# Selected keys put into the logits' buffer by Pool for each DSA head, in place of a mask matmul on TensorE

### What is the reference?

```python
def block(args):                       # one block of 128 queries
    ...
    score = jnp.where(key_pos[None, None, :] <= t[None, :, None], score, NEG)
    _, idx = lax.top_k(score, k_sel)
    c_sel = jax.vmap(lambda cb, ib: cb[ib])(c_kv, idx)
    dist = t[None, :, None] - idx
    bias = jnp.moveaxis(rel_bias[t5_bucket(dist)], -1, 2)
    logits = (jnp.einsum('bqhc,bqkc->bqhk', ql, c_sel).astype(jnp.float32) * (HEAD_DIM ** -0.5)
              + bias.astype(jnp.float32))
    logits = jnp.where((dist >= 0)[:, :, None, :], logits, NEG)
    p = jax.nn.softmax(logits, axis=-1).astype(c_kv.dtype)
    return jnp.einsum('bqhk,bqkc->bqhc', p, c_sel)
```

### What was edited?

`nident`, `drop` and the mask matmuls go. DVE turns `score` in place into 0 for a taken key and -1e30 for another. Pool adds the causal mask once to the last 128 columns of `bias` (layer 1 only), and for each DSA head writes `bias + score` into the slot of `lg` that will hold the head's logits (`addend`, two operations, 128 x 128 and 128 x 256); from the fifth head on it waits for the exponential of the head four before. `maxima` reads that in place of `bias` and waits for it. Pool's order becomes: two more of the `scale` operations (numbers 4 and 5), the mask on `bias` (layer 1), addends of heads 0 and 1, `scale` 6 and 7, addends of heads 2 and 3, and then the `share` operations, with two addends after those of heads 1 and 3; the two operations that put the mask on `decay` come two heads later.

```diff
+            def addend(l, h):
...
+                s = h % 4
+                if h >= 4:
+                    pool.wait_ge(pr_out, l * 2 * NH + (h - 3))
+                for at, m in ((slice(0, P), P), (slice(P, S3), S)):
+                    t = nc.gpsimd.tensor_tensor(lg[:, s, at], bias[:, h, S - m:S], score[:, at], ALU.add)
+                t.then_inc(addend_out, 1)
...
-                scale(l, 4, NWIDE)
+                scale(l, 4, 6)
+                if l == 0:
+                    pool.wait_ge(bias_in, 16)
+                    pool.wait_ge(const_in, 16)
+                    nc.gpsimd.tensor_tensor(bias[:, :, P:S], bias[:, :, P:S],
+                                            cmask[:, P:S].unsqueeze(1).to_broadcast([P, NH, P]), ALU.add
+                                            ).then_inc(bias_set, 1)
+                    pool.wait_ge(bias_set, 1)
+                pool.wait_ge(drop_out, l + 1)
+                addend(l, 0)
+                addend(l, 1)
+                scale(l, 6, NWIDE)
+                addend(l, 2)
+                addend(l, 3)
                 for hh in range(2 * NH):
                     share(l, hh)
-                    if hh == 1:
+                    if hh in (1, 3):
+                        addend(l, hh + 3)
+                        addend(l, hh + 4)
+                    if hh == 3:
                         pool.wait_ge(decay_in, (l + 1) * 16)
...
-                    if hh in (1, 3):
-                        nc.gpsimd.tensor_tensor(decay[:, :, (hh - 1) * P:hh * P], decay[:, :, hh // 2 * P + P:hh // 2 * P + S],
+                    if hh in (3, 5):
+                        at = (hh - 3) // 2
+                        nc.gpsimd.tensor_tensor(decay[:, :, 2 * at * P:(2 * at + 1) * P], decay[:, :, (at + 1) * P:(at + 2) * P],
...
                     for i in range(2):
-                        if g == 0:
-
-                            nc.tensor.matmul(ps[:, LOGB + i, 0:S3], nident[:], drop[:], start=True, stop=True)
-                    for i in range(2):
                         rows = slice(HD * i, HD * i + HD)
                         nc.tensor.matmul(ps[:, LOGB + i, 0:P], feat[rows, q, 0:P], feat[rows, key, 0:P],
-                                         start=g == 1, stop=True, skip_group_check=True)
+                                         start=True, stop=True)
...
-                pe.wait_ge(drop_out, l + 1)
                 pe.wait_ge(relu_out, l * NH + NH)
...
+                    if g == 0:
+                        dve.wait_ge(addend_out, l * NH + h + 1)
...
-                        add = bias[:, h, S - n:S] if g == 0 else decay[:, h, at]
+                        add = lg[:, s, at] if g == 0 else decay[:, h, at]
...
-                nc.vector.scalar_tensor_tensor(out=drop[:], in0=score[:], scalar=TAKEN, in1=noncausal,
-                                               op0=ALU.not_equal, op1=ALU.max).then_inc(drop_out, 1)
+                nc.vector.tensor_scalar(score[:], score[:], TAKEN, NEG, ALU.not_equal, ALU.mult).then_inc(drop_out, 1)
```

More of the change, by code:

```diff
@@ L114, in trunk @@
         cst = sb("cst", [P, NC])
-        nident = sb("nident", [P, P], BF16)
         bias = sb("bias", [P, NH, S])
@@ L139, in trunk @@
         top8 = sb("top8", [P, NB, 8])
-        drop = sb("drop", [P, S3], BF16)
         lg = sb("lg", [P, 4, S3])
@@ L194, in trunk @@
         table_out, bias_in, out_done = sems("table_out bias_in out_done")
-        half_set, nident_set, rb_set, tab_mm, tab_sb = sems(
-            "half_set nident_set rb_set tab_mm tab_sb")
+        half_set, rb_set, tab_mm, tab_sb = sems(
+            "half_set rb_set tab_mm tab_sb")
         hi_front, hi_back = sems("hi_front hi_back")
@@ L215, in trunk @@
         idx_mm, relu_out, score_out, top_step, drop_out = sems("idx_mm relu_out score_out top_step drop_out")
+        bias_set, addend_out = sems("bias_set addend_out")
         va_mm, va_out, vf_mm, vf_out = sems("va_mm va_out vf_mm vf_out")
@@ L342, in _ @@
                 split_front(l, 5, 1)
-                scale(l, 4, NWIDE)
+                scale(l, 4, 6)
[12 more added lines that the diff above has]
+                addend(l, 3)
                 for hh in range(2 * NH):
                     share(l, hh)
-                    if hh == 1:
+                    if hh in (1, 3):
+                        addend(l, hh + 3)
+                        addend(l, hh + 4)
+                    if hh == 3:
                         pool.wait_ge(decay_in, (l + 1) * 16)
-                        pool.wait_ge(const_in, 16)
-                    if hh in (1, 3):
-                        nc.gpsimd.tensor_tensor(decay[:, :, (hh - 1) * P:hh * P], decay[:, :, hh // 2 * P + P:hh // 2 * P + S],
+                    if hh in (3, 5):
+                        at = (hh - 3) // 2
+                        nc.gpsimd.tensor_tensor(decay[:, :, 2 * at * P:(2 * at + 1) * P], decay[:, :, (at + 1) * P:(at + 2) * P],
                                                 cmask[:, P:S].unsqueeze(1).to_broadcast([P, NH, P]), ALU.add
@@ L863, in logits @@
                         nc.tensor.matmul(ps[:, LOGB + i, P:S3], feat[rows, q, P:S], feat[rows, key, :],
-                                         start=g == 1, stop=True, skip_group_check=True).then_inc(qk_mm, 1)
+                                         start=True, stop=True).then_inc(qk_mm, 1)
                 def turn(hh):
@@ L1344, in mix @@
                 back(6)
-                dve.wait_ge(bias_in, 16)
                 for p in range(NPAIR + 2):
@@ L1397, in _ @@
             dve.wait_ge(id_in, 16)
-            nc.vector.tensor_scalar(nident[:], ident, NEG, None, ALU.mult).then_inc(nident_set, 1)
             for b in range(NB):
```

### What did one profiled run look like?

One profiled execution on the slowest core, in us unless ns is written; L12 is line 12 of the kernel. 1 busy time (PEld: TensorE's weight loads), 2 busy tenths in 40 slices (PEclk: granted clock), 3 DMA queues, 4 the chain that ended last, 5 costly groups with the idle time before them and its releaser, 6 DMA issues.

```text
span 1003.3 us, 16520 instructions
## 1 busy us (share of the span) xinstructions
PE 992.9 (99%) x5650; PEld 844.2 (84%) x5650; DVE 755.8 (75%) x1504; ACT 540.0 (54%) x978; POOL 134.2 (13%) x152
## 2 busy tenths in 40 slices
PE   9999999999999999999999999999999999999997
PEld 8888888888878888888888888889887788888885
DVE  6887777678667887777788777777786688777775
ACT  5555555566565555555555555555755555555553
POOL 1000000018761000000000000000197500000001
PEclk9999999999999999999999999999999999999999
DMA  8665555765534665555536555554563446555541
GB/s 297 205 205 188 187 187 188 251 225 173 208 106 151 218 196 188 188 188 188 189 128 212 191 187 189 187 187 148 185 210 131 167 150 223 191 188 188 188 146 42
DMA packets 38165, 184.76 MB, mean 184 GB/s; under 512 B 3904, under 2 KB 8176, under 8 KB 23920
## 3 DMA queue, kind: packets, MB, share of 16 engines
q1 hardware_dynamic: 33408, 178.60, 53.6%
q10 hardware_dynamic: 4720, 5.67, 1.8%
HBM read 183.18 MB, written 2.64 MB: 185 GB/s over the span
## 4 chain that ended last, share of the span: by engine, by line
PE 98%; DVE 1%; DMA 0%; ACT 0%; POOL 0%; issue 0%; DVEq 0%
PE ps L627 33%; PE ps L628 17%; PE ps L621 13%; PE ps L623 12%; PE ps L622 12%; PE ps L707 1%; PE ps L637 1%; PE ps L872 1%; PE ps L641 1%; PE ps L638 1%; PE ps L884 1%; PE ps L863 1%; PE ps L859 1%; DMA cst<-consts 0%; DVE wlo L1092 0%; PE ps L717 0%
## 5 line engine op out<-in xcount | busy, mean ns | idle before, releaser
L627 PE MATMUL ps<-xboth,whi 128*128 128x512 f32 x1440 | 508.0, 395 | 0.0
L628 PE MATMUL ps<-xboth,wlo 128*128 128x256 f32 x1440 | 403.4, 280 | 0.0
L627 PEld LDWEIGHTS ps<-xboth,whi 128*128 128x128 f32 x1440 | 269.9, 187 | 63.9 <-issue 1.0
L628 PEld LDWEIGHTS ps<-xboth,wlo 128*128 128x128 f32 x1440 | 272.0, 189 | 3.6
L1092 DVE TENSOR_TENSOR wlo<-raw,whi 128x1024 fp32r<-128x1024 f32 (+2 forms) x215 | 251.4, 1206 | 6.0 <-ACT whi L366 5.3
L366 ACT CAST whi<-raw 128x1024 fp32r<-128x1024 f32 (+1 forms) x222 | 217.5, 1029 | 7.4 <-PE ps L623 7.4
L1098 DVE TENSOR_TENSOR wlo<-raw,whi 128x1024 fp32r<-128x1024 f32 (+1 forms) x110 | 132.8, 1208 | 101.6 <-ACT whi L370 101.5
L408 ACT ACTIVATE sig<-hg 128x256 f32<-128x256 f32 x88 | 36.9, 420 | 199.0 <-DVE hg L1171 182.4
L370 ACT CAST whi<-raw 128x1024 fp32r<-128x1024 f32 (+1 forms) x112 | 112.8, 1007 | 53.4 <-PE ps L623 53.0
L623 PE MATMUL ps<-whi,hlo 128*128 128x512 f32 x352 | 138.9, 395 | 0.0
L622 PE MATMUL ps<-wlo,hhi 128*128 128x512 f32 x352 | 138.8, 394 | 0.0
(11 more groups left out here) (174 smaller groups left out, 1185.4 us busy)
## 6 DMA issues: line engine op xcount, KB each, us to landing
raw<-stream SPq DMA_DIRECT2D x111, 1024.0 KB, 5.2
raw<-stream SPq DMA_DIRECT2D x113, 512.0 KB, 3.6
decay<-table ACTq DMA_DIRECT2D x2, 1024.0 KB, 8.8
table<-table ACTq DMA_DIRECT2D x1, 1524.0 KB
X<-x SPq DMA_DIRECT2D x2, 512.0 KB, 5.4
bias<-table ACTq DMA_DIRECT2D x1, 1024.0 KB, 5.5
out<-feat SPq DMA_DIRECT2D x3, 256.0 KB, 2.4
cst<-consts SPq DMA_DIRECT2D x1, 576.0 KB, 11.2
```

The costliest lines, as they stand in the source:

```text
L627: nc.tensor.matmul(ps[:, bank, :], a[0], xboth[:, k, :], start=k == 0, stop=False)
L628: return nc.tensor.matmul(ps[:, bank, 0:S], a[1], xhi[:, k, :], start=False, stop=k == KT - 1)
```

### How long did it take before?

| | |
|---|---|
| time, median of 3 runs | 1005.8 us (1005.06 to 1005.88) |
| time of the profiled execution | 1005.14 us |
| its span | 1003.3 us |
| busy PE / PEld | 992.9 (99%) / 844.2 (84%) us |
| busy DVE / ACT / POOL | 755.8 (75%) / 540.0 (54%) / 134.2 (13%) us |
| chain that ended last | PE 98%, DVE 1% |
| granted TensorE clock | 0.998 |
| HBM read | 183.18 MB, 185 GB/s |
| POOL busy, 248 to 276 us (DSA heads of layer 1) | 22.31 of 28 us |
| DVE busy, 248 to 276 us | 19.32 of 28 us |

### What did the forecast say?

TensorE was taken to bound the kernel; removing mask matmuls saves 2.7 us, giving 1003.1 us if nothing comes late, and about half a microsecond of stall in layer 1 makes 1003.6 us, range 1002.6 to 1005.5.

### Faster or slower?

The edit hardly moved the run time (+0.39%).

The changed kernel takes 1009.57 us (median of 6 runs, 1009.15 to 1009.71), the kernel before 1005.72 us beside it (1005.06 to 1006.24). The ratio is 1.0039, with a 95% interval of 1.0028 to 1.0050: slower by 3.85 us, outside the forecast range. The profiled executions have spans of 1007.9 and 1003.3 us.

A forecast was written before the change was run, and what follows sets the result against it.

The forecast's parts named there:

- save 0.34 us a pair: TensorE, DSA pairs: without the two mask matmuls logits follow the transpose sooner, 0.34 us per pair, 2.7 us over both layers.
- VectorE stops while it waits for an addend: Layer 1, Pool's list before the first transpose: VectorE's waiting should let Pool run nearly as fast as undisturbed.
- quiet pace: Pool undisturbed, 0.74 us per 128x256 operation: the list from 245.82 to the first normalization ends at 257.3, 1.9 us to spare.
- stall of half a microsecond: Expected TensorE wait for Pool in layer 1, about half a microsecond, with none later.
- halfway pace: Pool at 1.13 us per 128x256 operation: the list up to layer 1's first normalization ends at 263.4.
- the quiet total: Pool's undisturbed list before layer 1's first transpose: scales 1.5, mask 3.0, addends 4.4, scales 1.5, normalization 1.1 us.
- The strongest way to a slower kernel: Pool at 1.13 us per 128x256 operation: TensorE stands 4.2 us in layer 1, 1007.3 us; slower by over 0.2%: chance 0.11.
- layer 2, and heads behind the first: Layer 2 has no mask on the bias: even at 1.13 us per 128x256 operation Pool ends about 258.8, costing nothing.

### Why was the prediction wrong?

The main cause of the slower kernel: Pool, with the addends in its queue, does its operations beside VectorE's weight splits at a pace that makes three normalizations late, and TensorE, which had no wait there, stands 2.57 + 0.43 + 1.55 = 4.55 us for them; in the profiled execution the stalls and the half clock behind the longest of them moved TensorE's start times by 6.7 us, against 2.7 us saved. Pool's list up to the first normalization of layer 1 took 16.0 us, and 11.2 us with the splits cut. With the addends taken out the kernel took 1002.78 us against 1009.57 with them, and with VectorE's splits around the first heads cut to 8 columns, all of Pool's work kept, 1003.57 us.

- That the sixteen mask matmuls leave TensorE's queue and save 0.34 us a pair, 2.7 us in all, was right: without the addends the kernel was 2.55 us faster than before (1002.78 against 1005.33).
- The step that failed is "VectorE stops while it waits for an addend, which should let Pool go at nearly its quiet pace", with the stall of half a microsecond that was drawn from it. The prediction gave Pool's list up to the first normalization 11.5 us at the quiet pace, to end at 257.3, and 17.6 us at the halfway pace, to end at 263.4. It ended at 262.0. VectorE stood only 0.72 and 0.48 us ahead of its first two row maxima of layer 1, where it waits for the addends (the profile names no releaser, but the second starts at 254.76 and the addends of the first two heads end at 254.71). Its weight splits took 9.45 of the list's 16.0 us (timeline of DVE, changed kernel; the rows between are left out):

```profile
246.19 1.76 DVE L1119 TENSOR_TENSOR wlo<-raw,whi 128x1024 fp32r<-128x1024 f32 x1
248.20 1.43 DVE L1113 TENSOR_TENSOR wlo<-raw,whi 128x1024 fp32r<-128x1024 f32 x1
249.89 2.69 DVE L1113 TENSOR_TENSOR wlo<-raw,whi 128x1024 fp32r<-128x1024 f32 x1
253.64 0.28 DVE L1266 CUSTOM_DVE_ANT_0 lg<-ps,lg 128x128 f32<-128x128 f32 x1 [0.72 <-issue]
254.76 0.29 DVE L1266 CUSTOM_DVE_ANT_0 lg<-ps,lg 128x128 f32<-128x128 f32 x1 [0.48 <-issue]
257.39 3.00 DVE L1113 TENSOR_TENSOR wlo<-raw,whi 128x1024 fp32r<-128x1024 f32 x2 [1.66 <-ACT whi L392]
```

With the splits cut short the list ended at 257.2, so the quiet total was right and the choice of the pace was wrong. The total was right in part by luck: the mask on the bias took 2.00 us where 3.0 was priced, and the normalization 1.75 where 1.1 was. The evidence against the quiet pace was there: the four scales before the change took 1.52 us each where one alone took 0.74.
- The strongest way to a slower kernel was named, with a chance of 0.11 for any slower kernel: a stall of 4.2 us in layer 1 and 1007.3 us. The place and the slower pace of Pool were right. The stall was 2.57 us, and two terms were missing in that sum; that layer 1 lost 4.30 us of TensorE's start times in all, close to the 4.2, is luck.
- The first missing term is the clock, in the profiled execution. After TensorE had stood for 2.57 us, the granted clock was 0.50 (1.2 GHz) for 3.2 us of full work, and the way from the first transpose to the second took 4.76 us in place of 3.20. The page "TensorE: Matmul & The Clock Gate" of the Trainium skill, section "What's actually happening", describes a gate that halves the array's clock by how busy TensorE has been; the trace agrees with the 0.50. The net cost of that stretch is smaller than its 1.56 us, an estimated 0.3: TensorE reached the eighth head of layer 1 at 285.42, and Pool, busy without a gap, had that head ready only at 285.15.
- The second is layer 2, and heads behind the first, which the prediction took for free. There the addends of the first two heads took 4.32 us at 744.88, where they took 2.25 with VectorE's splits cut, and TensorE stood 0.43 us at the first transpose. Later, the addends of heads six and seven (counted from zero) and two masks of 2.00 us on the decay, which the change puts behind them, kept Pool busy without a gap up to the eighth normalization. That one fell together with splits of VectorE, took 3.5 us, and was 1.55 us late (timeline of POOL, changed kernel; the rows between are left out):

```profile
767.53 2.00 POOL L376 TENSOR_TENSOR decay<-decay,cst 128x1024 f32<-128x1024 f32 x1
772.90 2.00 POOL L376 TENSOR_TENSOR decay<-decay,cst 128x1024 f32<-128x1024 f32 x1
776.57 1.67 POOL L325 TENSOR_TENSOR rinv<-rsum,mone 128x2 f32<-128x2 f32 x1
778.32 1.80 POOL L328 TENSOR_TENSOR pr<-pr,rinv 128x128 f32<-128x128 f32 x2
```

With the mask on the bias moved away and the decay masks cut to one head, the stall at the eighth head was gone in both layers (1005.26 against 1008.78 us with the decay masks whole).
- The mask on the bias, the largest new operation (2.99 us), is not the cause by itself: done in Pool's idle time, it took the 2.57 us and the half clock away, but TensorE then stood 0.43 and 1.45 us in layer 1 as it does in layer 2, and the kernel took 1008.78 us, 0.9 us of it a new wait that the moved operation made.

### What carries over to other kernels?

Work that leaves a full engine for an idle one is free only while the idle one has slack ahead of each hand-over, at the pace it has in that company: price Pool's operations beside VectorE's by the slow rows, not by the undisturbed one, and walk through its queue to every point where TensorE comes back, not only the first. In the profiled execution the matmuls behind the longest stall ran at half clock, which made it 1.56 us dearer up to the next head; but while the late engine has more late work behind it, most of such a difference can come back at its next hand-overs (by the estimate from layer 1, all but 0.3 us here), so count the loss at the last head where TensorE meets Pool late, not stall by stall.

### What did the runs show of the hardware that was not expected?

- In the rows of these runs Pool and VectorE's splits do not both go a little slower beside each other; they look as if one waits until an operation of the other is over. A VectorE subtraction of 8 columns took 1.96 us and ended with the Pool operation of 2.44 us that ran beside it; two VectorE operations of one 128x128 input each took 2.21 us in place of 0.48 beside a Pool operation of 2.00 us; and Pool's 128x1024 addition took 2.99 us beside VectorE's splits and 2.00 without. The page "SBUF — State Buffer" of the Trainium skill, section "Who interferes with whom", calls the port pair that the two engines share an exclusive lock that is held for a whole instruction, also by a VectorE instruction with two SBUF inputs against a Pool instruction that reads SBUF. The first and the third number agree with it; the second is of a VectorE operation with one tensor input, which that section lists only for some modes, and no run here shows the mode. Not every VectorE operation was held up: one of 128x256 that reads PSUM took 0.41 us at 249.56, beside Pool's mask on the bias.
- In the profiled executions a stall of 2.57 us in TensorE's full stream was followed by 3.2 us at a granted clock of 0.50; stalls of 1.42 to 1.55 us were followed by no such stretch.
